# Weight blocks issued by GpSimd's software queue instead of SyncE, in one phase of a hybrid decoder block

## What was changed

GpSimd issues the loads of projection blocks 4 to 19 and of all gate blocks, through the software queue and with semaphores of their own; blocks 0 to 3 stay as they were. GpSimd's products with `own_bm` are woven between the loads. SyncE keeps the constants, the stores of `own_a`, the gathers and the stores of the inverted blocks; each gather now follows directly on the store of the last group that it reads.

```diff
+        w_more_in = ph.sems("w_more_in", BUFS)
...
-            STORE_LAG = 9
-            gathers_at = {STORE_LAG + 2 * s + 1: s for s in range(SLOTS_16 - 1)}
-
-            def load_gates(g):
-                if g >= GBUFS:
-                    sp.wait_ge(sig["gates"], g - GBUFS + 1)
-                sp.dma_start(WG[g % GBUFS][:], io["w_gates"][g].rearrange("p (b c) -> p b c", c=GATE)).then_inc(g_in[g % GBUFS], 16)
...
-            for n in range(BUFS, N):
-                sp.wait_ge(sig["mm"], n - BUFS + 1)
-                load_block(sp, k, io, "w_own", n)
-                if 0 <= n - STORE_LAG < len(groups):
-                    store_a(n - STORE_LAG)
-                if n in gathers_at:
-                    gather(gathers_at[n])
-                if n % 4 == 3 and n // 4 <= GBUFS:
-                    load_gates(n // 4 - 1)
-            gather(SLOTS_16 - 1)
-            for g in range(GBUFS, GATES):
-                load_gates(g)
+            for j in range(len(groups)):
+                store_a(j)
+                if j % 2 == 0:
+                    gather(j // 2)
...
+            def load_gates(g):
+                pool.dma_start(WG[g % GBUFS][:], io["w_gates"][g].rearrange("p (b c) -> p b c", c=GATE)).then_inc(g_in[g % GBUFS], 16)
+
+            def load_more(n):
+                pool.dma_start(W[n % BUFS][:], io["w_own"][n].rearrange("p (b c) -> p b c", c=P)).then_inc(w_more_in[n % BUFS], 16)
...
-            for j in range(len(groups)):
-                pool.wait_ge(sig["e"], j + 1)
-                pool.wait_ge(sig["bm"], j + 1)
-                mul(used(E[j], j), used(E[j], j), used(BM[j % 2], j)).then_inc(sig["eb"], 1)
+                if j < 2:
+                    pool.wait_ge(sig["mm"], j + 1)
+                    load_more(BUFS + j)
+            for n in range(2, N - BUFS):
+                pool.wait_ge(sig["mm"], n + 1)
+                load_more(BUFS + n)
+                if n in (4, 8, 12):
+                    load_gates(n // 4 - 1)
+                j = n - 3
+                if 0 <= j < len(groups):
+                    pool.wait_ge(sig["e"], j + 1)
+                    pool.wait_ge(sig["bm"], j + 1)
+                    mul(used(E[j], j), used(E[j], j), used(BM[j % 2], j)).then_inc(sig["eb"], 1)
+            for g in range(GBUFS, GATES):
+                pool.wait_ge(sig["gates"], g - GBUFS + 1)
+                load_gates(g)
...
-                pe.wait_ge(w_in[n % BUFS], 16 * (n // BUFS + 1))
+                if n < BUFS:
+                    pe.wait_ge(w_in[n], 16)
+                else:
+                    pe.wait_ge(w_more_in[n % BUFS], 16 * (n // BUFS))
```

## The program it belongs to

```python
proj = jnp.einsum('bld,dn->bln', h, w_in)
xp, qkv, z, b_logit, a_logit, gate_pool, gate_delta = jnp.split(proj, cuts, axis=-1)
y_pool = _causal_multiscale_pool(xp, pool_w) * pool_scale
q, k, v = jnp.split(silu(_causal_depthwise_conv(qkv, conv_w)), 3, axis=-1)
...
# per chunk of 64 tokens and head
a_mat = where(strict, einsum('nbhid,nbhjd->nbhij', kb, kc) * decay, 0)
sol = triangular_solve(eye + a_mat, rhs, lower=True, unit_diagonal=True)
...
o = o * silu(z)
merged = sigmoid(gate_pool) * y_a + sigmoid(gate_delta) * y_b
```

## Baseline

| what | value |
|---|---|
| time, median of 3 | 1090.08 us (1087.33 to 1091.77) |
| profiled execution, span of the slowest core | 1103.4 us (all cores 1076.5 to 1103.4) |
| busy share TensorE, VectorE, ScalarE, GpSimd | 70%, 51%, 21%, 42% |
| own phase in the span | about 257 to 413 us |
| granted TensorE clock, 285 to 325 us | 0.91 |
| granted TensorE clock, 325 to 378 us | 0.65 |
| granted TensorE clock, 378 to 412.7 us | 0.98 |

### One profiled run, no edit

One profiled execution on the slowest core, in us unless ns is written; L12 is line 12 of the kernel. 1 busy time (PEld: TensorE's weight loads), 2 busy tenths in 40 slices (PEclk: granted clock), 3 DMA queues, 4 the chain that ended last, 5 costly groups with the idle time before them and its releaser, 6 DMA issues. The chain is left out here.

```text
span 1103.4 us, 14221 instructions; the slowest of 8 cores (1076.5 to 1103.4 us)
## 1 busy us (share of the span) xinstructions
PE 774.3 (70%) x5552; PEld 587.7 (53%) x5552; DVE 566.2 (51%) x1144; ACT 231.7 (21%) x467; POOL 460.1 (42%) x420
## 2 busy tenths in 40 slices
PE   1599999996864786999988684255828290909096
PEld 1489999995664675888853384222303040404042
DVE  5835455454573243666741275776363737360615
ACT  2432223222210221332320010211212130201021
POOL 4700000003210004988820038557675758584840
PEclk9999999998996796999997676568868696969598
DMA  5111111206844371111375079999999999999991
GB/s 176 58 41 39 48 49 39 69 29 100 200 138 131 88 206 46 37 34 36 127 235 189 0 225 324 325 329 325 325 322 324 331 315 322 327 325 327 323 327 60
DMA packets 76472, 200.68 MB, mean 182 GB/s; under 512 B 24550, under 2 KB 33382, under 8 KB 74870
## 3 DMA queue, kind: packets, MB, share of 16 engines
q0 software_dynamic: 36864, 134.23, 37.3%
q1 hardware_dynamic: 39542, 65.55, 20.5%
HBM read 194.21 MB, written 5.55 MB: 181 GB/s over the span
## 5 line engine op out<-in xcount | busy, mean ns | idle before, releaser
L1482 PE MATMUL peer_acc<-kT,peer_diag 128*128 128x512 f32 x192 | 90.1, 627 | 69.5 <-ACT peer_diag L1515 68.9
L1482 PE MATMUL peer_acc<-vT,peer_diag 128*128 128x512 f32 x192 | 90.2, 628 | 64.9 <-ACT peer_diag L1515 25.6
L1515 ACT ACTIVATE peer_diag<-const_ident,peer_act 128x128 f32<-128x128 f32 x120 | 45.5, 398 | 308.5 <-DVE peer_act L1576 148.0
L1569 DVE SCALAR_TENSOR_TENSOR vT<-vT,h_own 128x1024 f32<-128x1024 f32 x52 | 63.7, 1229 | 79.3 <-DMA vT<-in_peer_u,peer_idx 74.6
L1482 PEld LDWEIGHTS peer_acc<-kT,peer_diag 128*128 128x128 f32 x192 | 38.4, 202 | 120.3 <-ACT peer_diag L1515 72.7
L1482 PEld LDWEIGHTS peer_acc<-vT,peer_diag 128*128 128x128 f32 x192 | 38.4, 202 | 115.3 <-issue 88.9
L1569 DVE SCALAR_TENSOR_TENSOR kT<-kT,h_own 128x1024 f32<-128x1024 f32 x52 | 63.7, 1234 | 49.6 <-DMA kT<-in_peer_u,peer_idx 44.8
L698 POOL MEMSET own_eps<- 128x1 f32 x1 | 0.1, 98 | 194.9 <-POOLq L97 194.9
L436 PE MATMUL kv_m<-hT_hi,kv_wl 128*128 128x260 f32 x480 | 77.9, 285 | 0.0
L436 PE MATMUL kv_m<-hT_lo,kv_wh 128*128 128x260 f32 x480 | 77.8, 285 | 0.0
L436 PE MATMUL kv_m<-hT_hi,kv_wh 128*128 128x260 f32 x480 | 77.4, 283 | 0.0
(11 more groups left out here) (326 smaller groups left out, 1536.2 us busy)
## 6 DMA issues: line engine op xcount, KB each, us to landing
w_kv<-in_w_kv SPq DMA_DIRECT2D x16, 512.0 KB, 4.4
own_wg<-in_w_gates SPq DMA_DIRECT2D x8, 1024.0 KB
w_query<-in_w_query SPq DMA_DIRECT2D x16, 512.0 KB
w_own<-in_w_own SPq DMA_DIRECT2D x10, 512.0 KB, 7.0
own_w<-in_w_own SPq DMA_DIRECT2D x10, 512.0 KB, 7.5
ln_x<-in_x SPq DMA_DIRECT2D x8, 512.0 KB, 3.3
vT<-in_w_branches SPq DMA_DIRECT2D x1, 4096.0 KB, 22.4
mix_w_out<-in_w_out SPq DMA_DIRECT2D x1, 4096.0 KB
```

The source lines that it names most:

```text
L1482: last = nc.tensor.matmul(ACC[:, c, :], DIAG[n % DIAGS][:], ROWS[i % RING][:, c * 512:(c + 1) * 512], start=n == 0, stop=n == len(on_tenso ...
L1515: nc.scalar.activation(DIAG[n % DIAGS][:], k["ident"][:], ACT.Copy, scale=ACTV[:, s:s + 1]).then_inc(sig["diag"], 1)
L1569: stt(out=u, in0=u, scalar=1.0, in1=k["h1"][:], op0=ALU.mult, op1=ALU.mult, accum_out=HID[:, s:s + 1]).then_inc(sig["dot"], 1)
```

## On the chip

Change in run time: +2.4%.

The changed kernel takes 1118.65 us, median of 4 runs (1112.02 to 1124.79), against 1090.92 us for the kernel before (4 runs, 1087.33 to 1095.22): ratio 1.0245, interval 1.0197 to 1.0293. Some executions of every kernel here run some per cent longer with one half of the cores at a lower clock; the medians are over all executions, the ratios leave those out. The kernel is slower by 27.7 us; 23.9 us faster was forecast.

The account below looks back on a forecast made before the run. TensorE's waits for weights were taken as the bound: 31.0 us plus 12 us of faster blocks, 43 us; less about 4, 10 and 6 us leaves 23 us, so 1090 - 23 = 1067 us, range 1053 to 1082 us.

Parts of the forecast that it names:

- The loads would come earlier and TensorE would wait less: Own phase, slowest core: weight issues leave SyncE's stream, removing at most 31.0 us of TensorE's waits ahead of projection blocks.
- An issue at 362.05: SyncE's stream, second half of own phase: a block's weights issued only after four gathers taking 8.93 us, though its buffer was free.
- a gap of 5.36 us: TensorE's idle time before a projection block, put down to the weight issue at 362.05 behind four gathers.
- The sum: Own phase: 31.0 us of waits plus 12 us from faster blocks, 43 us as the bound; 23 us left after deductions.
- The row loop would start when the last blocks are through: End of own phase: VectorE's row loop and twenty stores, starting at 397.84 and taking 12.41 us, move forward with the blocks.
- About 10 us was set aside for the stores and gathers: Deduction from the 43 us: stores and gathers become the longest stream, each receipt waited for directly, and VectorE waits for them.
- the sentence on how the change could cost time: GpSimd issues costing several us, held-up products, crawling loads; sixteen blocks 2 us later each give 1122 us; slower chance 0.07.
- loads crawling beside small packets: Part of the strongest way to the other side: weight loads slowed by small packets; no separate size given.
- GpSimd would have the time: GpSimd is idle between products; an issue took 0.99 us for half a megabyte; fourteen of sixteen come after its first products.
- a way to the other side: Slower case: GpSimd's issues cost several us each and hold up its products for VectorE's masks; slower by over 0.5%: 0.07.
- Some six slow blocks would get 2.0 us back each: TensorE's projection blocks after gaps: 4.21 us at the lower clock instead of 2.23 us; 12 us in all.

## Afterwards

### Why the prediction was wrong

It forecast 1067 us; the kernel takes 1118.65 us, on the other side of the kernel before. The main cause: the stream of small stores and gathers, not the weights, decides when VectorE's row loop can start, and the change made that stream slower. SyncE's waits for stores to land went from 9.1 us to 70.2 us, and the issue of its last gather was over at 396.46 instead of 374.40.

Two causes are shown. One is the order: each gather now stands directly behind the stores that it reads. The other is crowding: the gate loads, in a queue of their own, run beside the last stores. With the gathers one group later alone the kernel took 1104.5 us (ratio to the kernel before 1.0160), with the last five gate loads back behind the last gather alone 1104.99 us (1.0132), with both 1093.33 us, the same as the kernel before in the same runs (0.9988, 0.9959 to 1.0018). The own phase, which had grown by 21.2 us, shrank by 12.9, 11.6 and 23.6 us.

A third cost overlaps with these: with the same loads issued by ScalarE the own phase shrank by 14.7 us and the kernel took 1101.59 us, still 1.31% (0.73 to 1.89) over the one before. The three add up to more than 21.2 us, so they are not shares of it. That the earlier weights hid part of them is the likely reason and not shown.

Point by point:

- The loads would come earlier and TensorE would wait less. This held: its waits for projection weights fell from 31.0 us to 12.8 us, and the last block began at 367.99 instead of 377.89.
- An issue at 362.05, late behind four gathers, was named for a gap of 5.36 us. That gap ended at 357.65, ahead of this issue; the load that ended it had been issued at 347.77. The late issue belongs to the next gap, 4.66 us. The sum does not change by it.
- The row loop would start when the last blocks are through, so the final stores would move forward with the blocks. This is the step that failed. In the trace before, the last gather's issue ended at 374.40 and its packets at 375.79; in the trace after, the loop started 0.5 us behind the last packet. So the gather had landed at about 376.3, within 2 us of the loop's start at 378.08 (0.7 to 2.4 us, worked out in this way for each of the eight cores). Two waits ended almost together, and the list of waits named only the later one, VectorE's for TensorE's `own_ss`. Earlier blocks could bring those 2 us and no more, unless the gathers moved too. After the change VectorE was through with the blocks at 368.3 and then idle for 30.2 us until the last gather landed.
- About 10 us was set aside for the stores and gathers, as the longest stream. The mechanism was right and its size was not: from the first store to the last gather's issue the stream took 77.1 us before and 102.3 us after, 25.2 us more. The old order let each gather but the last wait for stores issued one group earlier, which had mostly landed. Moving the gathers of the kernel before right behind their stores, with every load left in place, cost 1.72% (1.07 to 2.38), with 41.3 us of waits for stores to land; there the loss went by way of the weight issues behind the gathers, so it is no measure of the order's share here.
- That bulk loads and small transfers would hinder each other stood only in the sentence on how the change could cost time, and there as loads crawling beside small packets. It went the other way round, the small stores crawled beside the loads. One store of 128 KB took 2.7 us to move when nothing else ran, 8.1 and 9.0 us beside gate loads of 1 MB. So the last stores landed 19.7 us after their issue with these loads beside them (DMA engines 0.82 busy), and 8.1 us after it, three stores' time, with the loads held back (0.13 busy). The Trainium skill, page "DMA: Bandwidth & Descriptors", section "Issuing engines are not separate DMA queues", says that DMAs of the scalar, sync and gpsimd engines run on the same 16 DMA engines and interleave. The traces agree, by these numbers. The same page, section "Anatomy of one DMA — SWDGE (gpsimd) path", fits a DMA of that path as 2.0 us plus the bytes at 436 GB/s and puts most of the 2.0 us down to the write receipt; by it, as an estimate, a store of 128 KB takes 2.3 us. The stores here, which go by the other path, took 2.7 us of packets, at 48 GB/s, and 0.4 us more, so the measurement decides.
- GpSimd would have the time, with fourteen of the sixteen loads behind its first products. This was half right. An issue through the software queue took 0.60 us, as cheap as supposed. But two loads stood among those products, and GpSimd's wait for block 1 ahead of the second held the third product of decays until 270.39, where it had started at 262.49. With the same loads issued by ScalarE that product started at 262.38 and the first store was issued at 286.68 instead of 294.13. So the hold-up of GpSimd's products, named only as a way to the other side, did come, though not by dear issues. It is not the whole: the stream of stores and gathers was 96.3 us long there, against 77.1 us before.
- Some six slow blocks would get 2.0 us back each. This did not come to count, since TensorE's blocks no longer set the end. Three of the last five still took 4.1 to 4.2 us.

The gain on the weights is not to be had by order alone. With all gathers behind all stores, and the last gate loads behind those, SyncE waited for no receipt between stores, yet the row loop started at 379.30: the stores' issues took 2.6 us each in the middle instead of 0.56 us, and the last of them was over 15 us after VectorE had written its group. What the record shows of the limit is that the packets of a store go out two at a time, 2.7 us for 128 KB, so seventeen stores need some 46 us even undisturbed. Why only two, and whether SyncE's issues are held up by stores still in its queue, no run here tests. The own phase grew by 21.2 us at the median core and the time by 27.7 us (21 to 32 by the interval); the difference of some 6 us between the two was not followed.

### What to carry to other kernels

When a stream of an engine is relieved of some issues, look at what those issues did for the rest: here the weight loads between a store and its gather were the time in which the store landed. Before counting a wait as gain, ask which other wait would end next at the same place, since a profile names only the last; if that one ends within 2 us, the gain is 2 us. Bulk loads that nobody needs yet should stay behind the small transfers that somebody waits for, and a second queue takes that order away. When a transfer seems slow to land on idle DMA engines, read their busy share first: 0.13 of 16 was two engines at work, not idle ones.

### What was not expected of the hardware

- Stores of 128 KB in pieces of 1 KB moved two packets at a time: 2.7 us for one store, 48 GB/s, with the DMA engines 0.13 busy, and 8.1 to 9.0 us for one beside the gate loads of the other queue, with them 0.82 busy.
- The issue of such a store by SyncE is not a constant: 0.56 us in the middle in the kernel before, 2.6 us and up to 9.2 us with the weights in the software queue and the stores one behind another.
- The granted clock followed the gaps as before: 0.76 from 330 to 374.5 us in the changed kernel, between its two levels of 1.2 and 2.4 GHz, where TensorE waited for `own_a` and for weights, and 0.93, near the higher one, in the gate blocks behind them. In the kernel before, with longer waits for weights, it was 0.62 in the first of these stretches.
